# Attention's first tile normalised in the mixers' last steps, queries kept by tile, and a reordered last tile of the gated layer

## The diff under test

Attention's norm and part of its first projection move into the phases ahead:

- S5: the squares of tile 0 come behind ScalarE's last conversion, the sum behind TensorE's last gate product, the normalised tile (in a buffer of its own, `x_h0`) between VectorE's last additions. Four of tile 0's eight query chunks are projected there too.
- GLA: squares of tile 0 and of the memory, both sums, both reciprocal roots and the normalised tile come before the fence. In the last tile, group 0 of the projection of the tile ahead comes before `pe_Lo(C, t, 0)`, groups 1 to 3 before `pe_Lo(C, t, 1)`, and the samples' projection behind that.
- The memory is loaded before the fences and its squares go to its own buffer. In layer 0 its four weights are issued before the fence is passed. In layer 1 weights 1 and 3 wait for the memory's norm, as the memory lies in slot 1.
- Queries: one buffer per tile in place of one for all.

```diff
     def fence(e, k):
+        arrive(e)
+        passed(e, k)
-    m_memT = nc.alloc_sbuf_tensor_at("s_memT", [P, KD, NMEM], F32, offset=ar.at - 16384)
+    m_memT = [nc.alloc_sbuf_tensor_at(f"s_memT{i}", [P, KD, NMEM], F32, offset=a) for i, a in enumerate((ar.at - 16384, f_wup_at + 8192))]
-    x_qa = ar("x_qa", [P, KD, TT], BF16)
+    x_qa = [ar(f"x_qa{i}", [P, KD, 512], BF16) for i in range(3)]
...
+    x_h0 = nc.alloc_sbuf_tensor_at("s_x_h0", [P, KD, 512], BF16, offset=(ar.at + 31) // 32 * 32)
...
-        square(0), norm(0), mn(), q(0), square(1), norm(1)
+        if l == 0:
+            square(1), mn(0), q(0, (4, 5)), norm(1), mn(1), mn(2), q(0, (6, 7))
+        else:
+            square(1), mn(2), q(0, (0, 1)), norm(1), q(0, (2, 3, 4, 5, 6, 7))
         mkv(0), q(1), square(2), norm(2)
 def pool_x(l):
-        for p in range(l, 4):
-            pool_x_wkv(l, p)
+        if l == 1:
+            pool_x_wkv(l, 2)
+            pool.wait_ge(memn_ok.at(l))
+            pool.flush()
+            pool_x_wkv(l, 1)
+            pool_x_wkv(l, 3)
 def pe_gla():        # last tile, t = g_last - 1
+        pe_La(C, t, 0)
+        pe_La(C, t, 1)
+        pe_r(C, t)
...
+        pe_r(C, g_last)
+        pe_Lu(C, t, 0)
...
+        pe_G(C, t - 1, (0,))
+        pe_Lo(C, t, 0)
+        pe_Lu(C, t, 1)
+        pe_F(C, g_last)
+        pe_G(C, t - 1, (1, 2, 3))
+        pe_Lo(C, t, 1)
+        pe_F(C, t)
+        pe_G(C, g_last)
+        pe_G(C, t, (0, 1))
+        pe_x_norm(1, 0, 4)
+        pe_mn(1, 1, 4)
+        pe_G(C, t, (2, 3))
 def act_gla():
+        act_x_square(1, 0)
+        act_mn(1, 0)
+        act_x_norm(1, 0)
+        act_mn(1, 1)
 def dve_gla():
         dve_G(C, g_last)
         dve_F(C, g_last - 1)
-        dve_G(C, g_last - 1)
+        dve_G(C, g_last - 1, (0, 1))
+        dve_x_norm(1, 0)
+        dve_G(C, g_last - 1, (2, 3))
 def pe_s5():
         for ti in range(NU):
             pe_s5_post(ti)
+            if ti == NU - 1:
+                pe_x_norm(0, 0, 0)
             if ti >= 1:
                 pe_s5_x(ti - 1)
         pe_s5_x(NU - 1)
+        pe_x_q(0, 0, (0, 1, 2, 3), 0)
 def act_s5():
+            if ti + 2 == NU:
+                act_x_square(0, 0)
+        act_x_norm(0, 0)
+        act_x_q(0, 0, (0, 1, 2, 3))
 def dve_s5():
-            if ti >= 1:
+            if 1 <= ti < NU - 1:
                 dve_s5_x(ti - 1)
+        dve_s5_x(NU - 2, range(4))
+        dve_x_norm(0, 0)
+        dve_s5_x(NU - 2, range(4, KD))
         dve_s5_x(NU - 1)
+        dve_x_q(0, 0, (0, 1, 2, 3))
 def pool_program():
-        fence(pool, 1)
+        arrive(pool)
+        pool_x_wkv_first()
+        passed(pool, 1)
```

More of the change, by code:

```diff
@@ L234, in fence, with arrive, passed @@
     def fence(e, k):
+        arrive(e)
+        passed(e, k)
+    def arrive(e):
         e.flush()
         e.h.drain().then_inc(fence_sem, 1)
+    def passed(e, k):
+        e.flush()
         e.h.wait_ge(fence_sem, 5 * (k + 1))
@@ L619, in emit @@
     m_at = (ar.at + 31) // 32 * 32
-    m_memn = ar("memn", [P, KD, NMEM], BF16)
+    m_memn = [ar("memn", [P, KD, NMEM], BF16), nc.alloc_sbuf_tensor_at("s_memn1", [P, KD, NMEM], BF16, offset=m_at - 1024)]
     x_rss = nc.alloc_sbuf_tensor_at("s_x_rss", [P, 256], F32, offset=m_at)
@@ L645, in emit @@
     ar.at = f_wdn_at + 16384
-    x_qa = ar("x_qa", [P, KD, TT], BF16)
-    MR = 7
[L648 to L652, removed]
+    x_qa = [ar(f"x_qa{i}", [P, KD, 512], BF16) for i in range(3)]
+    x_pT = [ar(f"x_pT{i}", [P, 2, 512], BF16) for i in range(2)]
+    x_qs = ar("x_qa4", [P, KD, NS], BF16)
+    x_h0 = nc.alloc_sbuf_tensor_at("s_x_h0", [P, KD, 512], BF16, offset=(ar.at + 31) // 32 * 32)
+    x_qa += [ar("x_qa3", [P, KD, 512], BF16), x_qs]
+    x_rstd = ar("x_rstd", [P, 512], F32)
+    x_pT.append(ar("x_pT2", [P, 2, 512], BF16))
+    x_rs = [ar(f"x_rs{i}", [P, 512], F32) for i in range(2)]
+    m_nm = ar("nm", [P, 2, KD], F32)
+    MR = 7
+    m_st = [nc.alloc_sbuf_tensor_at(f"s_m_st{i}", [P, 512], F32, offset=ar.spot[f"x_pT{i}"] if i < 3 else keep.at + 24576 + 2048 * (i - 3)) for i in range(MR)]
     ld_mem = sg("ld_mem", None)
@@ L693, in x_seqs, with x_walk @@
         return range(upto(i - 1) if i else 0, upto(i))
-    def x_walk(square, norm, q, mn, mkv, score, rest, seq, wo, seq_end, fsquare, fnorm):
-        square(0), norm(0), mn(), q(0), square(1), norm(1)
+    def x_walk(l, square, norm, q, mn, mkv, score, rest, seq, wo, seq_end, fsquare, fnorm):
+        if l == 0:
+            square(1), mn(0), q(0, (4, 5)), norm(1), mn(1), mn(2), q(0, (6, 7))
+        else:
+            square(1), mn(2), q(0, (0, 1)), norm(1), q(0, (2, 3, 4, 5, 6, 7))
         mkv(0), q(1), square(2), norm(2)
@@ L757, in sp_x @@
     def sp_x(l):
-        Y.dma_start(out=m_memT[:], in_=I["memT"].rearrange("k p m -> p k m")).then_inc(*ld_mem.dma(l, 0))
-        Y.dma_start(out=m_nm[:], in_=I["normmem"]).then_inc(*ld_mem.dma(l, "all"))
         for g in range(8):
@@ L774, in sp_x, with act_mn @@
         sp.wait_ge(ld_conv.at(l, "b"))
-    def act_mn(l):
+    def act_mn(l, stage):
+        if stage == 0:
+            if l == 1:
+                act.wait_ge(ss_ok.at(C.nm, g_last - 1))
+            act.wait_ge(ld_mem.at(l, "all"))
+            act(A.activation(m_memn[l][:], m_memT[l][:], AF.Square)).then_inc(*msq_ok.done(l))
+        if stage != 1:
+            return
         functions(LN_EXP)
-        act.wait_ge(ld_mem.at(l, "all"))
-        act.wait_ge(ss_ok.at("x", l, x_order[0]))
-        act(A.activation(x_sq[:, :, :NMEM], m_memT[:], AF.Square)).then_inc(*msq_ok.done(l))
         act.wait_ge(mss_ok.at(l))
@@ L785, in act_mn, with pe_mn, dve_mn @@
         act(A.activation(x_rs[0][:, :NMEM], x_rs[0][:, :NMEM], AF.Exp, scale=-0.5)).then_inc(*rcp_ok.done("m", l))
-    def pe_mn(l):
-        ps = take(("mss", l), turn(3, 8), mrms_ok.at(l))
+    def pe_mn(l, stage, lo=3):
+        if stage != 1:
+            return
+        ps = take(("mss", l), turn(lo, 8), mrms_ok.at(l))
         pe.wait_ge(msq_ok.at(l))
         for k in range(KD):
-            i = pe(T.matmul(ps[:, :NMEM], ones16[:], x_sq[:, k, :NMEM], start=(k == 0), stop=(k == KD - 1)))
+            i = pe(T.matmul(ps[:, :NMEM], ones16[:], m_memn[l][:, k, :], start=(k == 0), stop=(k == KD - 1)))
         i.then_inc(*mss_ok.done(l))
-    def dve_mn(l):
+    def dve_mn(l, stage):
+        if stage != 2:
+            return
         dve.wait_ge(rcp_ok.at("m", l))
         for k in range(KD):
-            i = dve(V.scalar_tensor_tensor(m_memn[:, k, :], m_memT[:, k, :], m_nm[:, l, k:k + 1], x_rs[0][:, :NMEM], ALU.mult, ALU.mult))
+            i = dve(V.scalar_tensor_tensor(m_memn[l][:, k, :], m_memT[l][:, k, :], m_nm[:, l, k:k + 1], x_rs[0][:, :NMEM], ALU.mult, ALU.mult))
         i.then_inc(*memn_ok.done(l))
@@ L807, in pe_mkv @@
                 for k in range(KD):
-                    i = pe(T.matmul(ps[:, 256 * c:256 * c + 256], w[:, k, 128 * (2 * (g % 2) + c):128 * (2 * (g % 2) + c) + 128], m_memn[:, k, :],
+                    i = pe(T.matmul(ps[:, 256 * c:256 * c + 256], w[:, k, 128 * (2 * (g % 2) + c):128 * (2 * (g % 2) + c) + 128], m_memn[l][:, k, :],
                                     start=(k == 0), stop=(k == KD - 1)))
@@ L811, in pe_mkv @@
             for k in range(KD):
-                i = pe(T.matmul(ps[:, :], m_memn[:, k, 128 * (g % 2):128 * (g % 2) + 128], w[:, k, :], start=(k == 0), stop=(k == KD - 1)))
+                i = pe(T.matmul(ps[:, :], m_memn[l][:, k, 128 * (g % 2):128 * (g % 2) + 128], w[:, k, :], start=(k == 0), stop=(k == KD - 1)))
         i.then_inc(*kv_ok.done(l, g))
@@ L827, in dve_mkv, with pe_x_norm @@
         dve(V.tensor_copy(m_st[kv_slot[g]][:], bank("mkv", l, g))).then_inc(*kvo_ok.done(l, g))
-    def pe_x_norm(l, o):
-        norm_pe(("x", l, x_order[o]), tl512[x_order[o]][1], x_sq, turn(3, 8))
+    def pe_x_norm(l, o, lo=3):
+        norm_pe(("x", l, x_order[o]), tl512[x_order[o]][1], x_sq if o else x_h0, turn(lo, 8))
     def act_x_norm(l, o):
@@ L840, in act_x_square @@
         s0, n, smp = tl512[ti]
-        if o == 1:
-            act.wait_ge(mss_ok.at(l))
-        norm_squares(("x", l, ti), ("x", l, x_order[o - 1]) if o else None, n, x_sq, lambda k: x[:, k, s0:s0 + n])
+        if o == 0:
+            act.wait_ge(s5x_ok.at(0, KD - 1) if l == 0 else C.x_ok.at(1, 3))
+            act.wait_ge(y_ps.at(3, 3) if l == 0 else C.v_ps.at(g_last - 1, NP_ - 1, C.dvc - 1))
+        norm_squares(("x", l, ti), ("x", l, x_order[o - 1]) if o else None, n, x_sq if o else x_h0, lambda k: x[:, k, s0:s0 + n])
     def dve_x_norm(l, o):
@@ L847, in dve_x_norm, with pe_x_q @@
         s0, n, smp = tl512[ti]
-        free = [q_ok.at(l, x_order[o - 1], KD - 1)] if o else []
-        norm_dve(("x", l, ti), n, x_rstd, lambda k: x[:, k, s0:s0 + n], 2 + l, lambda k: x_h[:, k, :n], free)
-    def pe_x_q(l, o):
+        free = [q_ok.at(l, x_order[o - 1], KD - 1)] if o > 1 else []
```

(99 more changed lines are left out.)

## The computation

```
for l in (0, 1):
    x += HGRN2 and S5 mixers (l = 0)  or  gated linear attention (l = 1)
    h = rms_norm(x, norm_cross[l])
    K, V = split(rms_norm(mem, norm_mem[l]) @ w_kv[l])   # 256 tokens; sampled sequences: cached K, V
    q = h @ w_q[l]                                       # 4 heads of 256
    x += softmax(q K^T / 16) V @ w_o[l]
    x += conv_ffn(rms_norm(x, norm_ffn[l]))
y = rms_norm(x, norm_final)
```

## The kernel as it stood

| | before |
|---|---|
| time, median of 3 (lowest to highest) | 2550.13 us (2549.99 to 2552.47) |
| profiled execution: time / span of the slowest core | 2552.68 us / 2550.9 us |
| spans of the 8 cores | 2534.4 to 2550.9 us |
| TensorE / VectorE / ScalarE / GpSimd busy | 2111.7 / 1812.3 / 1362.1 / 537.4 us |
| mean granted TensorE clock of the cores | 0.907 to 0.912 |

### Profiler output for the unedited kernel

How to read it: one execution, slowest core, us unless ns; L and a number is a source line. 1 busy time by engine, 2 the same in 40 slices (tenths; PEclk the granted TensorE clock), 3 DMA queues, 4 the chain that set the end, 5 groups by cost and what they waited for, 6 DMA issues and landing times.

```text
span 2550.9 us, 38865 instructions; the slowest of 8 cores (2534.4 to 2550.9 us)
## 1 busy us (share of the span) xinstructions
PE 2111.7 (83%) x14600; PEld 1145.2 (45%) x14772; DVE 1812.3 (71%) x3258; ACT 1362.1 (53%) x2572; POOL 537.4 (21%) x1205
## 2 busy tenths in 40 slices
PE   3788754577798899999978888886879889999994
PEld 2565523333344344444435656664434434444441
DVE  3666599973235899999985556553324599999996
ACT  3677661154333865666545565553324566665665
POOL 1344210001210222222221232311211122222210
PEclk9888885688899999999988899998889999999996
DMA  9211200217994411331344122126797213303104
GB/s 189 69 44 47 44 5 1 36 27 120 145 143 59 60 23 29 50 50 16 44 64 91 50 59 59 51 40 98 122 148 103 38 30 50 46 6 50 26 1 148
DMA packets 157372, 158.19 MB, mean 62 GB/s; under 512 B 9328, under 2 KB 128512, under 8 KB 157184
## 3 DMA queue, kind: packets, MB, share of 16 engines
q0 software_dynamic: 97296, 101.25, 28.9%
q1 hardware_dynamic: 59888, 54.45, 7.4%
HBM read 228.90 MB, written 28.02 MB: 101 GB/s over the span
## 4 chain that ended last, share of the span: by engine, by line
PE 56%; DVE 21%; ACT 10%; DMA 5%; issue 5%; POOL 2%; DVEq 0%; SPq 0%; POOLq 0%; ACTq 0%
PE bank L473 18%; PE bank L1250 8%; PE bank L492 8%; PE bank L1011 4%; PE bank L1652 3%; PE bank L859 3%; DMA s_x_kt<-kTc 3%; PE bank L1295 3%; DVE s_cc L570 2%; PE bank L326 2%; DVE s_x L597 2%; DVE s_cc L572 2%; ACT s_x_sq L308 1%; DVE s_x_h L334 1%; DVE s_c_S L1390 1%
## 5 line engine op out<-in xcount | busy, mean ns | idle before, releaser
L473 PE MATMUL bank<-s_f_h,s_wup 128*128 128x512 bf16 (+1 forms) x3442 | 635.0, 342 | 19.9 <-DVE s_x L597 13.3
L473 PEld LDWEIGHTS bank<-s_f_h,s_wup 128*128 128x128 bf16 x3520 | 296.2, 98 | 354.6 <-DVE s_x L597 15.7
L539 ACT COPY s_ext<-bank 128x512 f32<-128x512 f32 (+1 forms) x440 | 222.2, 505 | 233.7 <-PE bank L473 233.7
L492 PE MATMUL bank<-s_yb,s_wdn 128*128 128x512 bf16 (+1 forms) x1748 | 329.6, 345 | 20.8 <-ACT s_cc L542 18.6
L542 ACT ACTIVATE s_cc<-bank,s_cb,s_cw 128x512 f32<-128x512 f32 (+1 forms) x440 | 313.4, 714 | 0.0
L570 DVE SCALAR_TENSOR_TENSOR s_cc<-s_ext,s_cw,s_cc 128x512 f32<-128x512 f32 (+1 forms) x440 | 287.3, 653 | 22.0 <-ACT s_cc L542 19.7
L572 DVE SCALAR_TENSOR_TENSOR s_cc<-s_ext,s_cw,s_cc 128x512 f32<-128x512 f32 (+1 forms) x440 | 289.8, 659 | 15.6
L437 POOL COPY s_tail<-s_ext 128x2 f32<-128x2 f32 x352 | 122.9, 349 | 643.9 <-ACT s_ext L539 642.2
L492 PEld LDWEIGHTS bank<-s_yb,s_wdn 128*128 128x128 bf16 x1760 | 148.8, 99 | 194.4 <-ACT s_cc L542 26.7
L597 DVE TENSOR_TENSOR s_x<-s_x,bank 128x512 f32<-128x512 f32 x384 | 233.6, 681 | 0.0
L550 ACT ACTIVATE s_sa<-s_cc 128x512 f32<-128x512 f32 (+1 forms) x220 | 122.2, 556 | 134.5 <-DVE s_cc L572 133.7
(11 more groups left out here) (414 smaller groups left out, 3363.8 us busy)
## 6 DMA issues: line engine op xcount, KB each, us to landing
s_wup<-ffn_up POOLq DMA_DIRECT2D x20, 1024.0 KB, 14.2
s_x_kt<-kTc POOLq DMA_DIRECT2D x32, 512.0 KB, 20.1
s_x_vt<-vc POOLq DMA_DIRECT2D x32, 512.0 KB, 18.5
s_wdn<-ffn_dn POOLq DMA_DIRECT2D x10, 1024.0 KB, 22.7
s_x<-xT SPq DMA_DIRECT2D x8, 1024.0 KB, 25.7
s_wkv<-wkv POOLq DMA_DIRECT2D x8, 1024.0 KB, 22.9
s_c_sl<-st_gla SPq DMA_DIRECT2D x32, 256.0 KB, 3.3
gla_s<-s_c_sl SPq DMA_DIRECT2D x32, 256.0 KB, 3.1
```

The costliest lines, as they stand in the source:

```text
L473: i = pe(T.matmul(ps[:, :n], f_wup[r][:, k, half, 128 * j:128 * j + 128], f_h[ti][:, k, :], start=(k == 0), stop=(k == KD - 1)))
L492: i = pe(T.matmul(ps[:, :n], f_wdn[r][:, j, 128 * oc:128 * oc + 128], f_yb[si % 2][:, j, :n], start=(j == 0), stop=(j == gs - 1)))
L539: act(A.copy(ev[:, :, 2:L + 2], pv)).then_inc(*ext_ok.done(l, si, j, half))
```

## Timing with the edit

Change in run time: -0.78%.

| | before | changed |
|---|---|---|
| whole execution | 2549.99 to 2552.52 us | 2532.50 and 2532.96 us |
| ratio, 95% interval | | 0.9922, 0.9906 to 0.9939 |
| span of the slowest core, profiled | 2550.9 us | 2531.2 us |
| mean span of the 8 cores (own sum) | 2543.1 us | 2522.7 us |
| mean granted TensorE clock of the cores | 0.907 to 0.912 | 0.911 to 0.919 |

The change saved 18.6 us (2551.3, the median of before, less 2532.7).

A forecast was written before the change was run, and what follows sets the result against it. The prediction took the kernel to be bound by latency at two hand-overs, not engine throughput. Gains of 8 us in the first attention and 12 plus 1 in the second gave 2550 - 21 = 2529 us, 8 times in 10 between 2519 and 2540.

The forecast's parts named there:

- The kernel is bound by latency at two hand-overs: Into each attention: waiting, not any engine's throughput, sets the time; 15.2 us from fence to first projection, carried over to the second.
- Layer 0, net 8 us: First attention: 23 us leave the stage behind the fence, less 12 for the longer tail and 3 for the memory's norm.
- The tail gets about 12 us longer: S5 tail: takes in the sum of squares (3.6 us), the normalising pass (5.39 us) and half the projection (8 us).
- about 3 us: First attention, behind the fence: cost of the memory's own norm, hidden only in part behind the other half of the projection.
- Half the projection ahead of the fence: First attention: 8 us of query projection leave the stage behind the fence and enter the S5 tail.
- Layer 1, net 12 us and 1 for the clock: Second attention: 15 us of latency leave, tail gains 9, reordered last tile returns 6; better TensorE clock may add 1.
- its outputs no longer stand behind 9.5 us of the tile ahead's projection: Last tile before the second attention: reason given for the reordering to return about 6 us.
- Better clock may add 1: TensorE behind the gaps: a better granted clock might give 1 us beyond the second attention's net 12.
- The gain survives: Stages with the samples' keys, full of transfers: these start earlier by the same amount, so nothing saved is lost.
- The rival: Second attention: two weights wait some 7 us, keys' stream starts 5 later, first hand-over gains nothing: 2555 us; slower given 0.05.

## Review

### Why the prediction was right: direction and total; and which terms were wrong

The main cause: each attention's first tile was normalised by a chain of four dependent steps (squares, sum, reciprocal root, normalising pass) behind a fence, and TensorE's first query product came 15.2 us (layer 0) and 14.6 us (layer 1) after the fence had opened. The change runs that chain inside the phases ahead. With the chain and the early queries put back in layer 0 alone, the stretch from the S5 gate products to the first key products went from 77.2 to 84.3 us (84.2 before the change); with the queries alone put back it stayed at 76.7. With the norms back in layer 1 alone, the stretch from GLA's first projection to the key products went from 420.4 to 433.6 us (434.3 before). Forecast were 21 us less and a time of 2529 us; measured were 18.6 us less and about 2532.7 us, inside the range of 2519 to 2540. That the two stretches gave 20.9 us against a sum of 21 is partly luck, as terms missed in opposite directions.

1. "The kernel is bound by latency at two hand-overs": right. Busy times of VectorE and ScalarE are unchanged to 1.1 us, and the stretches around the hand-overs lost 20.9 us. The latency of 15.2 us was carried over to layer 1, where it measured 14.6. (The row at 573.59, read as the last addition to x, holds nine additions; nothing in the sum hangs on it.)

2. Layer 0, net 8 us: 7.0 measured, from terms that missed in opposite directions. "The tail gets about 12 us longer" was too small. From the first gate product to the opening of the fence it was 53.0 us before and 67.7 after (medians of the cores), 14.7 more. With all queries behind the fence and the norm ahead of it the same stretch was 58.9 us, so the norm costs the tail 5.9 us and the four query chunks 8.8, where the forecast of 12 less 8 for the queries leaves 4 for the norm. Part of the norm's cost had been left out: TensorE waited 2.76 us for banks, because VectorE's pass stood in front of its additions. On the other side, "about 3 us" for the memory's norm behind the fence, with 8 us of projection, made 11 us to the first key product, and 9.45 were measured.

3. Half the projection ahead of the fence was booked as a move without net effect (8 us in, 8 us out). It was: with all eight chunks behind the fence the stretch was 76.7 us instead of 77.2.

4. Layer 1, net 12 us and 1 for the clock: 13.9 measured. Two terms were wrong and nearly cancelled. The tail was to get 9 us longer by the norm and 6 shorter by the reordered tile, net 3; from GLA's first projection to the fence it got 2.3 to 2.4 us longer (403.9 before, 406.3 after). The norm's cost was 3.7 us: without it, in the new order, the stretch was 402.6 us (401.5 and 1.1 from the last product to the fence). Much of it ran beside TensorE's own products for the last groups. The reordered tile gave 2.8 us of tail with the norm in place (405.0 against 402.2 us to the last product) and 1.3 without it (402.8 against 401.5). The step that failed is "its outputs no longer stand behind 9.5 us of the tile ahead's projection". The new order moves only the first of that projection's four groups ahead of the first half's outputs, and leaves the other three ahead of the second half's. These three took 8.05 us from 1715.12 on, where the four had taken 9.46 us before. Ahead of them TensorE stood idle for 3.70 us, as before: by the kernel's rotation of banks the first of the three needed one that VectorE freed, with its update of GLA's state, only then. What left the path were one group and the samples' products.

5. "Better clock may add 1": the chunks behind the fence took 14.0 us instead of 15.9 to the first key product, so 1.9. With the old order of the tile they took 16.6, so 2.6 of the order's 5.4 us are a clock effect that the sum had not given to the order. The gains of norms and order do not simply add: the norms in the old order take 8.5 us off the stretch (434.3 to 425.8), the new order with the norms left behind the fence 0.7 (to 433.6), both together 13.9.

6. "The gain survives" the transfers of the samples' keys: right. Their first transfer was issued 14.2 us after the first key product in layer 0, before and after, and 15.6 and 13.9 us after it in layer 1. From the first key product to the feed-forward it took 221.0 us before and after in layer 1. In layer 0 the medians are 221.1 and 223.6, but with a spread from core to core of 219.6 to 226.4 before and 219.6 to 226.6 after. The kernel that keeps layer 0 as changed and puts back only layer 1's norms shows 220.0, and the one with only layer 0's chain put back 219.9; no loss is shown.

7. The rival, that two of the memory's weights held back until its norm delay the keys' stream in layer 1, did not come. They were issued 3.9 and 4.8 us behind the fence instead of 0.5 and 2.3 us, so 3.4 and 2.5 us later and not 7, the first of them at 1753.63 and still 10 us before the first key product.

The time fell less (18.6 us) than the mean core's span (20.4 us), since it is set by the slowest of eight cores and that was another core in each profile, core 6 before and core 1 after. The whole times of the four experiments, with intervals of about half a per cent to either side, did not part them; the stretches did.

### What to carry to other kernels

At a fence, look for the first long product behind it and ask which short dependent steps stand between: while they run, most engines are idle, and that time can be had by running them while the phase ahead still fills the engines, as long as they read only what is finished. It is not free: the norm made the tails ahead of the fences 5.9 and 3.7 us longer, for 14.6 to 15.2 us behind them. Work that is throughput on the same engine gained nothing by being moved ahead with them (76.7 against 77.2 us). Where a projection stands ahead of an urgent step to fill a wait, look at what its bank waits for: here three of its four groups started only when the 3.70 us wait was over, and the urgent outputs stood behind 8.05 us of them. This is read from the trace and the kernel's bank rotation; no run changed the banks.

### What was not expected of the hardware

The granted clock behind the fence of layer 1 depended on small shifts ahead of it. With 4.16 and 4.17 us of TensorE work in the 8 us ahead, the next 8 us were granted 0.71 with the old order of GLA's last tile and 1.00 with the new one, and 16 query products took 6.17 and 3.61 us. With the old order the granted clock over those 6.17 us was 0.58. Which shift decides it was not tried. The Trainium skill, "TensorE: Matmul & The Clock Gate", Part 1, says that the clock gate has two states, half rate and full rate, and that 512-column products start 426.7 ns apart at half rate and 215.7 ns at full. The mean of 3.61 us over 16 products, 226 ns, agrees with the full level and that of 6.17 us, 386 ns, with a stretch mostly at 1.2 GHz.

The stretch from the first key product to the feed-forward differed by up to 7 us between cores that run the same program (219.6 to 226.6 us), which is as much as layer 0's whole gain, while the feed-forward's 492 us agreed within 1.1 us. The granted clock of that stretch, 0.90 to 0.92, does not order the cores: 219.9 us went with 0.907 and 226.6 us with 0.902.
